# The first two expert products of a mixture-of-experts decoder, laid side by side on the column groups of TensorE

### What does this kernel compute?

```python
def expert_block(args):
    xb, e = args
    return (jax.nn.silu(xb @ w1[e]) * (xb @ w3[e])) @ w2[e]   # w1, w3: 1024x512, w2: 512x1024
...
y = y_disp.reshape(-1, d)[dest] * gate_sorted[:, None].astype(x.dtype)
return jax.ops.segment_sum(y, tok_sorted, num_segments=n_tok).reshape(b, s, d)
```

### Which lines change?

The two products of a round now share one bank and run interleaved: w1's output, in two halves of 256 columns, goes to column groups 0 and 1, w3's to groups 2 and 3. A half takes the blocks h and h+2 of the four blocks of 128 columns. The semaphore of the first product is gone, and everything that waited on it waits on `hid_done`. The tanh and the first gate product work on 64 partitions by 256 columns instead of 128 by 128; the second gate product is two instructions of 64 by 128, which put the hidden values back in the former layout.

```diff
-        hid, hidT, th, glu = carve(probT, [("n", (P,)), ("c s", (4, CAP)), ("n", (P,)), ("n", (P,))])
+        hid, hidT, th, glu = carve(probT, [("n", (P,)), ("c s", (4, CAP)), ("n", (S,)), ("n", (S,))])
+        th, glu = th[0:P // 2, :], glu[P // 2:P, :]
...
-            PARTS = (("moe_w1", "w1_used"), ("moe_w3", "hid_done"), ("moe_w2", "y_done"))
+            PARTS = (("moe_w1", "hid_done"), ("moe_w3", "hid_done"), ("moe_w2", "y_done"))
...
-                            sp.wait_ge((main.w1_used, main.hid_done, main.y_done)[m], i * SETS + (e0 + j - SETS + 1))
+                            sp.wait_ge((main.hid_done, main.hid_done, main.y_done)[m], i * SETS + (e0 + j - SETS + 1))
...
-                def hidden(fam, m, slot_, xg):
-
-                    w = ring[:, slot_, :].rearrange("p (k n) -> p k n", k=KC)
+                def hidden(fam, slot_, xg):
+
+                    ws = [ring[:, slot_ + m, :].rearrange("p (k a h n) -> p k h a n", k=KC, a=2, h=2) for m in range(2)]
                     for k in range(KC):
-                        for q in range(Q):
-                            ins = mm((b1, b3)[m][qs[q], 0:P], xg[:, k, :], w[:, k, q * P:(q + 1) * P],
-                                     start=(k == 0), stop=(k == KC - 1))
-                    ins.then_inc((fam.w1_used, fam.hid_done)[m], 1)
+                        for m in range(2):
+                            for h in range(2):
+                                ins = mm(b1[qs[2 * m + h], 0:S], xg[:, k, :], ws[m][:, k, h, :, :],
+                                         start=(k == 0), stop=(k == KC - 1))
+                    ins.then_inc(fam.hid_done, 1)
...
                     pe.wait_ge(loaded[3 * j], ready[0])
-                    hidden(main, 0, 3 * j, xgT)
                     pe.wait_ge(loaded[3 * j + 1], ready[1])
-                    hidden(main, 1, 3 * j + 1, xgT)
+                    hidden(main, 3 * j, xgT)
...
-                    stt(out=glu, in0=th, scalar=1.0, in1=banks[5][:, 0:P], op0=ALU.add, op1=ALU.mult).then_inc(fam.glu_done, 1)
+                    stt(out=glu, in0=th, scalar=1.0, in1=banks[5][0:P // 2, 0:S], op0=ALU.add, op1=ALU.mult).then_inc(fam.glu_done, 1)
...
-                    stt(out=hid, in0=glu, scalar=0.5, in1=banks[6][:, 0:P], op0=ALU.mult, op1=ALU.mult).then_inc(fam.hidden_ready, 1)
+
+                    for a in range(2):
+                        ins = stt(out=hid[a * 64:(a + 1) * 64, :], in0=glu[:, a * P:(a + 1) * P], scalar=0.5,
+                                  in1=banks[5][P // 2:P, a * P:(a + 1) * P], op0=ALU.mult, op1=ALU.mult)
+                    ins.then_inc(fam.hidden_ready, 1)
...
-                    v.wait_ge(main.hid_done, n1)
...
-                    a.wait_ge(fam.w1_used, n1)
-                    act(th, banks[5][:, 0:P], ACT.Tanh, scale=0.5).then_inc(fam.tanh_done, 1)
+                    a.wait_ge(fam.hid_done, n1)
+                    act(th, banks[5][0:P // 2, 0:S], ACT.Tanh, scale=0.5).then_inc(fam.tanh_done, 1)
```

More of the change, by code:

```diff
@@ L250, in __init__ @@
             def __init__(self, name):
-                self.w1_used = sem(f"{name}_w1_used")
                 self.hid_done = sem(f"{name}_hid_done")
@@ L401, in _ @@
                             with sp.If(n > 0):
-                                sp.wait_ge((over[L].w1_used, over[L].hid_done, over[L].y_done)[m], before + n)
+                                sp.wait_ge((over[L].hid_done, over[L].hid_done, over[L].y_done)[m], before + n)
                                 sp.sem_inc(held_over, 1)
-                            sp.wait_ge((main.w1_used, main.hid_done, main.y_done)[m], i * SETS + (e0 + j - SETS + 1))
+                            sp.wait_ge((main.hid_done, main.hid_done, main.y_done)[m], i * SETS + (e0 + j - SETS + 1))
                             sp.dma_start(ring[:, 3 * j + m, :], expert_weights(PARTS[m][0], L, i, j)).then_inc(loaded[3 * j + m], 16)
@@ L412, in _ @@
                     slot_uses[s] += TURNS
-                    slot_last[s] = ((main.w1_used, main.hid_done, main.y_done)[s % 3], e0 + NE - SETS + s // 3 + 1)
+                    slot_last[s] = ((main.hid_done, main.hid_done, main.y_done)[s % 3], e0 + NE - SETS + s // 3 + 1)
                 at[0] = 0
@@ L808, in _ @@
                 rotation[0] = 4
-                bX, b1, b3, bY = banks[4:8]
+                bX, b1, _, bY = banks[4:8]
                 qs = [slice(q * CAP, (q + 1) * CAP) for q in range(Q)]
@@ L891, in expert @@
                                 pe.wait_ge(fam.gathered, k1)
-                                hidden(fam, 0, 3 * j, more_xgT)
-                                hidden(fam, 1, 3 * j + 1, more_xgT)
+                                hidden(fam, 3 * j, more_xgT)
                                 pe.wait_ge(fam.disp_gated, k1)
@@ L1361, in expert @@
                                 v.wait_ge(fam.glu_done, k1)
-                                v.wait_ge(fam.hid_done, k1)
                                 glu_out(fam)
```

### Where does the old version spend its time?

How to read it: one execution, slowest core, us unless ns; L and a number is a source line. 1 busy time by engine, 2 the same in 40 slices (tenths; PEclk the granted TensorE clock), 3 DMA queues, 4 the chain that set the end, 5 groups by cost and what they waited for, 6 DMA issues and landing times.

```text
span 1561.5 us, 39311 instructions
## 1 busy us (share of the span) xinstructions
PE 1202.1 (77%) x16430; PEld 843.9 (54%) x16431; DVE 385.5 (25%) x1017; ACT 155.0 (10%) x455; POOL 62.1 (4%) x88
## 2 busy tenths in 40 slices
PE   7999999966767767667669999997778666666652
PEld 6884547544545545445547866655555444444431
DVE  1863622251111111112114222252111111111113
ACT  0211401110000000000001001100000000000000
POOL 3000010010000000000001001020000000000001
PEclk9999999988999999989979999989999899998996
DMA  9655113168998999999992445134799999999992
GB/s 322 235 185 193 55 54 135 55 269 363 429 429 357 428 428 429 428 429 429 428 396 84 162 162 188 55 135 163 327 429 428 430 428 429 428 428 430 428 428 92
DMA packets 63203, 473.39 MB, mean 303 GB/s; under 512 B 4092, under 2 KB 9532, under 8 KB 38572
## 3 DMA queue, kind: packets, MB, share of 16 engines
q1 hardware_dynamic: 60940, 465.78, 72.8%
q0 software_dynamic: 2208, 6.81, 1.4%
HBM read 471.52 MB, written 1.05 MB: 303 GB/s over the span
## 4 chain that ended last, share of the span: by engine, by line
PE 51%; DMA 35%; issue 7%; DVE 5%; ACT 1%; POOL 0%; DVEq 0%; SPq 0%; POOLq 0%
DMA ring<-in_moe_w_dram 34%; PE bank L462 13%; PE bank L825 12%; PE bank L475 7%; PE bank L841 4%; PE bank L849 2%; PE bank L817 2%; PE bank L638 2%; DVE x L960 1%; DMA ring<-in_ev_w_in_dram 1%; PE bank L593 1%; PE bank L764 1%; PE bank L437 1%; PE bank L626 1%; ACT prob L1527 1%
## 5 line engine op out<-in xcount | busy, mean ns | idle before, releaser
L825 PE MATMUL bank<-ring,kT 128*32 128x128 f32 x8192 | 307.2, 316 | 217.8 <-DMA ring<-in_moe_w_dram 135.8
L825 PEld LDWEIGHTS bank<-ring,kT 128*32 128x32 f32 x8192 | 272.5, 128 | 258.4 <-DMA ring<-in_moe_w_dram 130.1
L462 PE MATMUL bank<-xT,ring 128*128 128x256 f32 x832 | 181.9, 380 | 4.2 <-DMA ring<-in_ev_w_in_dram 1.6
L462 PEld LDWEIGHTS bank<-xT,ring 128*128 128x128 f32 x832 | 158.0, 191 | 28.4 <-issue 4.7
L841 PE MATMUL bank<-ring,probT 128*32 128x256 f32 x2336 | 140.6, 381 | 32.7 <-DMA ring<-in_moe_w_dram 25.3
L1272 DVE SCALAR_TENSOR_TENSOR probT<-probT,bank 128x128 f32<-128x128 f32 x73 | 21.0, 288 | 493.9 <-ACT probT L1521 493.5
L841 PEld LDWEIGHTS bank<-ring,probT 128*32 128x32 f32 x2336 | 73.5, 109 | 93.2 <-DMA ring<-in_moe_w_dram 44.7
L475 PE MATMUL bank<-ring,oT 128*128 128x512 f32 x256 | 110.8, 593 | 3.8 <-issue 1.9
L849 PE MATMUL bank<-prob 32*128 32x256 f32 x1024 | 74.0, 400 | 32.0 <-ACT prob L1527 31.5
L475 PEld LDWEIGHTS bank<-ring,oT 128*128 128x128 f32 x256 | 48.3, 190 | 64.7 <-issue 64.7
L849 PEld LDWEIGHTS bank<-prob 32*128 32x128 f32 x1024 | 46.5, 184 | 64.6 <-ACT prob L1527 62.3
(11 more groups left out here) (268 smaller groups left out, 935.4 us busy)
## 6 DMA issues: line engine op xcount, KB each, us to landing
ring<-in_moe_w_dram SPq DMA_DIRECT2D x192, 2048.0 KB, 25.4
ring<-in_od_w_in_dram SPq DMA_DIRECT2D x6, 2048.0 KB, 16.2
ring<-in_ev_w_in_dram SPq DMA_DIRECT2D x4, 2048.0 KB, 16.4
ring<-in_xa_wq_dram SPq DMA_DIRECT2D x4, 2048.0 KB, 12.0
ring<-in_xa_wo_dram SPq DMA_DIRECT2D x4, 2048.0 KB, 11.3
ring<-in_mem_wk_dram SPq DMA_DIRECT2D x2, 2048.0 KB, 14.1
ring<-in_mem_wv_dram SPq DMA_DIRECT2D x2, 2048.0 KB, 11.2
ring<-in_ev_w_out_dram SPq DMA_DIRECT2D x2, 2048.0 KB, 7.8
```

The lines of the kernel that those rows point to most:

```text
L462: ins = mm(ps, w[:, k, c0:c0 + P], rhs[:, k, :], start=(k == 0), stop=(k == KC - 1))
L825: ins = mm((b1, b3)[m][qs[q], 0:P], xg[:, k, :], w[:, k, q * P:(q + 1) * P], start=(k == 0), stop=(k == KC - 1))
```

### What were the times without the change?

| What | Before |
|---|---|
| Median of 3 runs | 1562.74 us |
| Profiled execution | 1563.52 us, span 1561.5 us |
| TensorE matmuls | busy 1202.1 us (77%), 16430 instructions |
| VectorE, ScalarE | busy 385.5 us, 155.0 us |
| DMA over the span | 473.39 MB, mean 303 GB/s |
| Expert weights | 192 transfers of 2048 KB, 25.4 us from issue to landing |
| Chain that ended last | PE 51%, DMA 35%, issue 7%, DVE 5% |
| Granted TensorE clock, mean | 0.929 |

### What was predicted before the run?

Weights (full DMA engines) were taken to bound most of each expert stage, TensorE only where rounds pile up. The serial row's +13 us and shorter code's -10 us summed to +3 us: 1566 us, range 1554 to 1577.

### Did it help?

New time over old: 1.0151, so slower.

The changed kernel takes 1585.86 us (median of 4 runs, 1583.29 to 1589.8) against 1562.76 us: a ratio of 1.0151, 95% interval 1.0110 to 1.0192. It is slower by 23 us.

What follows compares the result with a forecast made beforehand.

Steps and rivals of the forecast that it cites:

- In the full stretches the change costs nothing: Through most of each expert stage, as from 1110 to 1500 us, weights bound the kernel, so the change adds 0 there.
- The row: Tanh, gate products and transpose, serial where rounds pile up: 2.1 us instead of 1.2, less 0.15 from products; +13 us.
- 16 rounds: Piled-up rounds gaining 0.8 us each: five at first start, four in the 468 to 507 us cluster, two ending, five second start.
- The shorter code: Each expert's body loses a third of its matmuls and weight loads; about ten issue stalls shrink 1 us each, -10 us.
- The rival: Stalls depend on jumps, nothing given back; w1's slot, released with w3's, restarts DMA later: 1576 us; slower by over 0.5%: 0.37.

### Why the prediction missed

The prediction was +3 us, 1566 us, with a range up to 1577 us; the kernel came out at 1585.86 us.

**The cause.** The change delays the moment at which the ring's slots come free, and the DMA engines, which set the time in most of both expert stages, run dry. Three waits do it: both products start only when w3 has landed, the gate row runs serially behind them, and w1's slot is released only with w3's. The kernel before with these three waits and none of the new shapes took 1.0176 times the time before, the change itself 1.0151. The change with slots that each hold half the depth of both matrices, so that the products start and release a slot as early as before, took 1.0056. In the changed kernel, around an expert with one further round, the slots came free 17.3 us after w3's landing instead of 13.0 and 14.8 us; the queued transfers lasted 15.6 us, and the engines fell from 429 to 76 GB/s for 3 us. The Trainium skill says in "DMA: Bandwidth & Descriptors" (section on the anatomy of one DMA) that DMA engines do not wait on semaphores; any such wait happens on the issuing sequencer before dispatch. The trace agrees: SyncE issued nothing from 707.2 us until 729.02 us, right after the release, and from 727 us on the engines had little left to do.

**"In the full stretches the change costs nothing."** This is the step that failed. That stretches with full DMA and a TensorE busy for 268 of 390 us leave room was read as if the room were without end. From 510 to 790 us the kernel before had no DMA gap at all; the changed one has gaps at three single further rounds there (390, 382 and 264 GB/s in their stretches), about 11 of the 18.8 us by which the two stages grew (estimated from each stretch's length and the share by which its rate lies under 429 GB/s). The stretch from which the step was read, 1110 to 1500 us in the second stage, holds one such round, at 1153.69 us; the first stage has three. A share of 1.01 says that the queue is not empty; it does not say how many microseconds of transfers stand in it. In the changed kernel's trace it was 15.6 us. The kernel before issued w1's next transfer 13.4 us after w3's landing and stayed full; the changed one issued it after 17.6 us.

**The row: +0.8 us in each of 16 rounds, +13 us.** The size per round was right: 5.76 us instead of 4.89 to the third product, 0.87 us. The products took 3.66 us, not the 3.55 predicted from a third product of about 1.8 us, which the line shown has at 1.91 us; and the 128 and 64 matmuls named there are records, two to a matmul. As the price of the places where rounds pile up the term was short. The cluster at 470 to 510 us and the second stage's start, nine of the 16 rounds, were put at about 7 us; estimated from the stretches as above they cost 6.4 and 7.2 us. With the tanh alone held back on the old shapes, a shorter row than the change's, the kernel took 1.0024 times as long; with the joint start alone 1.0032, with the late release alone 1.0042. These intervals overlap, so none of the three stands out. At the single further round the trace splits the 4.3 us by which w1's slot came free later: 1.8 us from the products that start together after the landing (5.35 us, against 3.54 us that were left of them before), 0.7 us from the row, and 1.8 us from the release at the end of the products instead of halfway.

**The shorter code: -10 us from stalls.** The size came near by luck: instead of ten stalls by 1 us each, two stalls on the first pass became shorter, by 6.2 and 4.8 us. From the first to the fifth expert of stage 1 the kernel before needed 57.8 us, with stalls of 7.43 and 7.64 us; the changed one 48.4 us, with 1.25 and 2.85 us in their place and a wait of 3.75 us for weights. Estimated from the rates, the stretch up to 470 us gained 5.6 us. The kernel with the three waits and the old code, which keeps a stall of 6.77 us there, has a first stage 6.3 us longer than the change and an equally long second one. At the first stage's last expert the first of the two stalls fell from 3.92 to 0.73 us, the second only from 3.41 to 3.09. The stalls after further rounds did not shrink: 3.93 and 3.58 us at the second stage's start, 3.93 and 3.48 us before.

**The rival: 1576 us, no stall given back and w1's slot released later.** The late release came true; that no stall is given back did not, as the first pass shows. It put the later release to the restarts after a pile of rounds, not to single further rounds, and it left out that both products start later. The release alone measured 1.0042, all three waits 1.0176.

**What stays open.** 5.1 us of the span's growth lie before the first expert, where the program is the same: from 320 to 330 us the granted clock was 0.52 in the changed kernel's profile (nearly all at 1.2 GHz) and 1.00 in the kernel's before (2.4 GHz). The profiles of the kernel with three waits and of the one with half-depth slots show a slow stretch there too, 0.60 and 0.62, and their first expert product came 9.5 and 8.0 us later than before; those with one or two waits do not. One profile each cannot tell chance from cause. In the cluster at 470 to 510 us the half-depth slots gave nothing back, 295 GB/s against 288 in the change and 357 before; the longer row and the new shapes, which that kernel keeps, are left as causes there, and neither was tried by itself.

### What carries over to other kernels?

Where a ring of buffers feeds a transfer-bound stage, ask of a change when each buffer comes free, counted from the landing of the one that starts the work, and compare it with the microseconds of transfers still queued; full DMA engines say nothing of that reserve. Fusing two products that each waited for its own buffer makes both wait for the later one and frees both at the end. If they must be fused, cut the buffers across the fused loop, so that each holds a part of both: here that gave back about two thirds of the loss, and was still slower than two separate products (1.0056).

### What did the runs show of the hardware?

The granted clock fell with the joint start. In the stretch from 1250 to 1400 us, with the DMA engines full in both, it was 0.91 before and 0.85 after, means over stretches at 1.2 and at 2.4 GHz. The first line is the kernel before, the second the changed one:

```profile
1250.00:1400.00 150.00, 98.17 (x1988) 67.47 (x1984) 20.84 (x63) 10.62 (x31) 0.00 (x0) 0.91 1.01 429
```

```profile
1250.00:1400.00 150.00, 100.93 (x1328) 55.68 (x1320) 23.78 (x70) 11.27 (x31) 0.00 (x0) 0.85 1.01 429
```

The same weights come in both, but one wait of 2.5 to 5.4 us per expert has replaced two, the first of 1.3 to 1.4 us and the second mostly of 2.9 us. After nine of the ten waits the same 64 records took 5.06 to 6.55 us, against 3.66 us where TensorE had stood still for only 0.57 us (1121.00 us). The joint start alone, with the old shapes, gave 0.83 in this stretch; the serial row alone 0.92 and the late release alone 0.88. The Trainium skill describes this in "TensorE: Matmul & The Clock Gate" (section on HAM oscillation; HAM is the unit that sets the clock gate of the title): a wait for DMA can throttle TensorE again, and the next tile then starts at the slow clock. The trace agrees: from 1257.6 to 1261 us, right after a wait of 5.37 us, the granted clock was 0.50 (1.2 GHz), and from 1263 to 1267 us 1.00 (2.4 GHz).

With w1 and w3 in transfers of 1 MiB in place of 2 MiB the engines streamed at 424 instead of 429 GB/s with the queue full, which is 1.2% where the transfers set the time. And 64 matmul records of 256 columns on four column groups took 3.66 us, 128 of 128 columns 3.70 us: halving the instructions gave TensorE 1%.
